# Conditioning products of the first feed-forward: four weight buffers and groups of four, in place of two buffers and pairs

## The chip, the cores and the metric

The kernel runs on one core of one Trainium2 chip. The metric is the device time of one execution in microseconds (us). The kernel before was timed three times; its median stands here, and one more execution was profiled.

## The reference, cut to what matters

One layer of a hybrid decoder on 1024 prompt tokens and 8 x 8 sample tokens, D_MODEL = 1024, D_FF = 2816, all in float32. Nine sequences (one prompt, eight samples) have a conditioning vector c each; from it come shift, scale and gate for three sub-layers:

```python
ada = jax.nn.silu(c) @ w_ada + b_ada          # w_ada: 1024 x 9216
sh1, sc1, g1, shm, scm, gm, sh2, sc2, g2 = split(ada, 9)
h = modulate(rms_norm(x, ln1), sh1, sc1)
x = x + 0.5 * g1 * swiglu(h, w_f1_up, w_f1_down)
h = modulate(rms_norm(x, ln_mix), shm, scm)    # then the mixer, gm
...
h = modulate(rms_norm(x, ln2), sh2, sc2)
x = x + 0.5 * g2 * swiglu(h, w_f2_up, w_f2_down)
```

What changes here is when and how `silu(c) @ w_ada` is computed; the sums are the same.

## The kernel before, in words

The residual `xT` lies transposed in SBUF, 8 tiles of 128 features by 1088 tokens. Every float32 product of the feed-forwards and the mixer is made of three matmuls on a high and a low part (`hh`, `hl`, `wh`, `wl`), written by `split_product`. Tokens go in three chunks of 384, 384 and 320 columns.

A feed-forward is 11 blocks (`NB`) of 256 hidden features (two tiles, f = 0 and 1). A block has six **units** `up(0)` to `up(5)` of 48 matmuls each (one tile f, one chunk c), and three `down(c)`. In a middle block the unit runs over f first (units 0 to 2 have f = 0); in the first and the last block of the first feed-forward it runs by chunk (units 0 and 1 are chunk 0, and so on). A unit waits for the product (`s_a`) of the unit two before it, since it reuses its two banks. ScalarE makes silu and the high parts, VectorE the product and the low parts. In the first block the third norm (chunk 2, tokens 768 on) is still being made while units 0 to 3 run; unit 4 waits for it. In the last block the order is `up(0..2), down(0), up(3), up(4), down(1), up(5), down(2)`, with the next sub-layer's norm laid between.

The 9216 columns of the conditioning sums are 18 **conditioning units** of 512 columns. Seven are made at the start (`ai`, `ai2`, eight matmuls in a row each), the other eleven in the first feed-forward, one per block. A unit is eight matmuls, one for each 128 rows of `w_ada` (a **slice**, 256 KB): `ada_rows(bank, k, w)` multiplies `silu(c)`, padded to 32 columns, by slice k into rows 32q to 32q+31 of the bank, q = k % 4, so the four values of q use four strips of 32 columns of TensorE's array; k < 4 starts the sum in its strip, k >= 4 adds to it. They are float32 matmuls, and the trace has two records for each. `ada_select` (four small matmuls) then adds the four strips up, and VectorE stores the result.

In the blocks the slices come through the two buffers `aws`. `ada_piece` waits for its slice and multiplies it; the code calls it twice behind each of the units 0 to 3: a **pair**. The DMAs are issued on SyncE's queue, in order: six weight tiles of a block (`load_w`, three buffers `ws`, each waits until VectorE has split what the buffer held, `s_wsp`), then the eight slices of the block (`load_ada`, each waits until the matmul that last used the buffer is done, `s_apc`), then the next block's weights.

`tmp` is a scratch area of eight times 384 columns: `tb(0)` to `tb(2)` serve the norms alone, `tb(6)` and `tb(7)` the feed-forward's products.

Of the kernel before, what the change touches and what calls it, by code (L numbers as in the profile page):

```python
# [23 lines left out]
KT = D // P  # L24
# [7 lines left out]
NB = NF // FB  # L32
# [14 lines left out]
AU = 512  # L47
# [78 lines left out]
def program(nc, i, o):  # L126
    es = ExitStack()

    def sem(name):
        return es.enter_context(nc.semaphore(name))  # L130
# [4 lines left out]
    with es:  # L135
# [7 lines left out]
        tmp = sb("tmp", [P, 8 * CMAX])  # L143
# [10 lines left out]
        with ExitStack() as ffn:  # L154
# [4 lines left out]
            with ExitStack() as first:  # L159
                aws = sb("aws", [P, 2, AU], F32, first)  # L160
# [39 lines left out]
        ps = [es.enter_context(nc.psum_tensor(f"bank{b}", [P, 512], F32)) for b in range(8)]  # L200
# [3 lines left out]
        s_cst = sem("constants_loaded"); s_small = sem("small_loaded"); s_ones = sem("ones_set")  # L204
        s_tr = sem("pe_start_transposes"); s_trev = sem("start_transposes_copied")
        s_cs = sem("silu_c_ready")
        s_aw = [sem(f"ada_weights_loaded{k}") for k in range(2)]
        s_apc = sem("ada_piece_used"); s_apf = sem("first_ada_sums"); s_asel = sem("ada_selected"); s_aevc = sem("ada_sums_copied")
        s_ada = sem("ada_unit_stored"); s_coef = sem("norm_coefficients")
        s_ws = [sem(f"weight_loaded{k}") for k in range(NWS)]  # L210
# [40 lines left out]
        def x_rows(t):  # L251
# [2 lines left out]
                return xin[:, t, :]  # L254
            return ws[:, t - 3, :] if t < 6 else tmp[:, D * (t - 6):D * (t - 5)]

        def square(q, k):

            return tb(6 + k % 2) if q < 3 else tb((0, 1, 3, 4)[k % 4])
# [22 lines left out]
        @block.sync  # L282
        def _(sp):
            sp.dma_start(cst[:, :], i["const"]).then_inc(s_cst, 16)
            for t in range(NX):
                src = i["x_prompt"][0, P * t:P * (t + 1), :] if t < 8 else i["x_sample"].rearrange("b t d -> (b t) d")
                sp.dma_start(x_rows(t)[0:P if t < 8 else NS, :], src).then_inc(s_x[t], 16)
            for u in range(4):
                sp.dma_start(ai[:, u, :, :], ada_unit(u)).then_inc(s_ai[u], 16)

            def load_w(n, slot, src):

                if not isinstance(n, int) or n >= NWS:
                    sp.wait_ge(s_wsp, n - NWS + 1)
                sp.dma_start(ws[:, slot, :].rearrange("p (k n) -> p k n", n=P) if len(src.shape) == 3 else ws[:, slot, :],
                             src).then_inc(s_ws[slot], 16)

            def load_ada(n, slot, src):
                if not isinstance(n, int) or n >= 2:
                    sp.wait_ge(s_apc, n - 1)  # L300
                sp.dma_start(aws[:, slot, :], src).then_inc(s_aw[slot], 16)

            def ffn_tiles(up, down, base, b, adas=None):

                srcs = []
                for f in range(FB):
                    for half in range(2):
                        c0 = b * (FB * P) + (F * half + P * f)
                        srcs.append(up[:, bass.ds(c0, P)].rearrange("(k p) n -> p k n", p=P))
                for f in range(FB):  # L310
                    srcs.append(down[bass.ds(b * (FB * P) + P * f, P), :])
                for t, src in enumerate(srcs):
                    load_w(b * 6 + (base + t), (base + t) % NWS, src)
                    if adas == "start" and t == NWS - 1:
                        for u in range(4, AU_FIRST):
                            sp.dma_start(ai2[:, u - 4, :, :], ada_unit(u)).then_inc(s_ai[u], 16)

                        sp.dma_start(o["pool_s"][0, :, 0:HALO - TSEQ, :], i["state_pool"][0, :, TSEQ:HALO, :]).then_inc(s_cp, 16)
                if adas is not None:
                    for k in range(KT):  # L320
                        load_ada(b * KT + k, k % 2,
                                 i["w_ada"][P * k:P * (k + 1), bass.ds(b * AU + AU_FIRST * AU, AU)])

            sp.wait_ge(s_tr, 2 * 6)
            ffn_tiles(i["w_ffn1_up"], i["w_ffn1_down"], W_F1, 0, "start")
            with sp.Fori(1, NB) as b:
                ffn_tiles(i["w_ffn1_up"], i["w_ffn1_down"], W_F1, b, True)

            for g, (kind, c, u) in enumerate(UNITS):
                if g == NU - 3:  # L330
                    sp.wait_ge(m_uc, 1)
                    sp.dma_start(o["pool_p"][0, 0, :, :], rows[0:HALO, :]).then_inc(m_ust, 16)
                    sp.wait_ge(m_uc, 2)
                    sp.dma_start(o["pool_s"][0, :, HALO - TSEQ:HALO, :], rows[NS:2 * NS, :]).then_inc(m_ust, 16)
                    sp.wait_ge(g_s, 16)
                    for j in range(2):
                        sp.dma_start(o["gla_p"][0, 0, 2 * j:2 * j + 2, :, :].rearrange("h d e -> (h d) e"),
                                     S[:, 16 % 3, j, :]).then_inc(m_st, 16)
                load_w(W_MIX + g, (W_MIX + g) % NWS, cols(i["w_in"], PROJ[u][2]) if kind == "p" else cols(i["w_out"], P * u))
                if g == NWS - 1:  # L340
                    sp.wait_ge(s_down[0], 24 * NB)
                    sp.wait_ge(s_act[0], 6 * NB)
                    sp.dma_start(wg[:, :], i["w_gk2"]).then_inc(m_ld, 16)
                    sp.dma_start(wp[:, :, :], i["w_pool"].rearrange("g p n -> p g n")).then_inc(m_ld, 16)
                    sp.dma_start(rows[0:NSEQ * HALO, :], i["state_pool"].rearrange("a b r d -> (a b r) d")).then_inc(m_ld, 16)
                    for j in range(2):
                        sp.dma_start(S0[:, j, :, :], i["state_gla"][0, :, 2 * j:2 * j + 2, :, :]
                                     .rearrange("s h d e -> (h d) s e")).then_inc(m_ld, 16)
            sp.wait_ge(g_s0, NSEQ)
            for j in range(2):  # L350
                sp.dma_start(o["gla_s"][0, :, 2 * j:2 * j + 2, :, :].rearrange("s h d e -> (h d) s e"),
                             S0[:, j, :, :]).then_inc(m_st, 16)
            sp.wait_ge(s_down[0], 24 * NB)
            ffn_tiles(i["w_ffn2_up"], i["w_ffn2_down"], W_F2, 0)
            with sp.Fori(1, NB) as b:
                ffn_tiles(i["w_ffn2_up"], i["w_ffn2_down"], W_F2, b)
            sp.dma_start(lnf[:, :], i["ln_final"].rearrange("(a d) -> a d", a=1).broadcast_to([P, D])).then_inc(s_lnf, 16)
            yp = o["y_p"][0].rearrange("(t p) d -> t p d", p=P)
            for t in range(9):
                sp.wait_ge(s_fo, t + 1)  # L360
                if t < 8:
                    sp.dma_start(yp[t], yst[:, t % NYST, :]).then_inc(s_out[t % NYST], 16)
                else:
                    sp.dma_start(o["y_s"].rearrange("b t d -> (b t) d"), yst[0:NS, t % NYST, :]).then_inc(s_out[t % NYST], 16)
            for k in range(NYST):
                sp.wait_ge(s_out[k], 16 * len(range(k, NX, NYST)))
            sp.wait_ge(m_ust, 32)
            sp.wait_ge(m_st, 64)
            sp.wait_ge(s_cp, 16)
# [3 lines left out]
        def _(pe):  # L373
# [9 lines left out]
            def ada_rows(bank, k, w):  # L383

                q = k % 4
                return pe.matmul(bank[32 * q:32 * q + 32, :], csT[:, k, :], w, start=(k < 4), stop=(k >= 4))  # L386

            def ada_piece(n, k, slot):
                pe.wait_ge(s_aw[slot], n * 64 + 16 * (k // 2 + 1))
                ada_rows(ps[7], k, aws[:, slot, :]).then_inc(s_apc, 1)  # L390

            def ada_select(bank):

# [11 lines left out]
            def ffn(which, base, b, q0, adas, first, last):  # L405
# [4 lines left out]
                def up(u):  # L410
# [16 lines left out]
                    if first and which == 1 and u == 0:  # L427
                        ones_sum(q0 + 2, CHN[2])
                    if adas:
                        if u < 4:  # L430
                            if u == 0:
                                pe.wait_ge(s_ada, b + AU_FIRST)
                            ada_piece(b, 2 * u, 0)
                            ada_piece(b, 2 * u + 1, 1)

                def down(c):
                    if c == 0:
# [294 lines left out]
        def _(act):  # L732
# [10 lines left out]
            def norm_squares(q, c, k_from=0, k_to=KT):  # L743
                n = CHN[c]
                for k in range(k_from, k_to):
                    depth = 2 if q < 3 else 4
                    if k >= depth or 0 < q < 3:
                        act.wait_ge(n_add, KT * q + k - depth + 1)
                    elif q:
                        act.wait_ge(n_lo, KT * q)  # L750
                    act.activation(square(q, k)[:, 0:n], xT[:, k, CH0[c]:CH0[c] + n], ACT.Square).then_inc(n_sq, 1)
# [26 lines left out]
            def ffn(which, base, b, first, last):  # L778
                for u in range(3 * FB):
# [16 lines left out]
                        norm_high(6 * which + 2, 2, LATE[u], LATE[u + 1])  # L796
                    if last and which == 0 and u == 3:
                        act.wait_ge(s_xacc[0], 24 * (NB - 1) + KT)
                        norm_squares(3, 0)
                    if last and which == 0 and u == 4:  # L800
                        norm_rsqrt(3, 0)
# [708 lines left out]
```

## Time and profile before

| what | value |
|---|---|
| median of 3 runs | 2152.92 us (2151.82 to 2154.35) |
| profiled execution, its own time | 2158.94 us |
| its span, first to last instruction | 2157.2 us |
| mean granted TensorE clock | 0.976 of full |
| TensorE busy (matmuls) | 2081.7 us, 97% of the span |
| VectorE busy | 1030.4 us, 48% |
| ScalarE busy | 551.5 us, 26% |
| DMA, mean over the span | 74 GB/s |

A busy TensorE isn't TensorE at its best: matmuls overlap, and their modelled ends make the records longer than the distance between starts. Distances between starts tell more. The profiled execution is 6.0 us slower than the median; differences are made on its rows and carried to the median.

### The profile page before, as it was taken

The page shows a single profiled execution, that of the slowest core. Times are in us where ns is not written, and L with a number is a line of the kernel's source. Part 1 is how long each engine was busy: PE and PEld are TensorE (multiplying, and loading weights), DVE is VectorE, ACT ScalarE, POOL GpSimd, SP SyncE. Part 2 cuts the span into 40 slices and gives each one's busy share as a digit, 9 for nine tenths or more (in the row PEclk, how much of TensorE's full clock was granted, in tenths as well). Part 3 has the DMA queues.
Part 4 walks back from the last instruction along what each step waited for, and adds up shares of the span by engine and source line. Part 5 has one row for each costly group of instructions (what it writes and reads, how often), then busy time and mean ns, then how long its engine had stood idle before and what let it go on. Part 6 is the DMA issues. An engine that isn't in the chain of part 4 may idle for free.

```text
span 2157.2 us, 31934 instructions
## 1 busy us (share of the span) xinstructions
PE 2081.7 (97%) x12627; PEld 1978.7 (92%) x12627; DVE 1030.4 (48%) x2060; ACT 551.5 (26%) x893; POOL 120.7 (6%) x139
## 2 busy tenths in 40 slices
PE   6899999999999999989999898999999999999997
PEld 3699999999999999978898888999999999999996
DVE  4753343344244334347666776544424443344336
ACT  2512111111111211245545553411121112111213
POOL 3100000000000000110303311100000000000000
PEclk7899999999999999999999998999999999999998
DMA  9323212212212321133343334111111111111102
GB/s 351 119 63 90 67 49 88 78 39 78 78 53 63 97 59 49 50 98 98 98 108 98 108 89 115 57 39 59 39 40 40 56 39 49 47 40 39 58 1 83
DMA packets 204050, 160.15 MB, mean 74 GB/s; under 512 B 5378, under 2 KB 177273, under 8 KB 203977
## 3 DMA queue, kind: packets, MB, share of 16 engines
q1 hardware_dynamic: 203821, 159.16, 24.6%
q8 instruction: 44, 0.72, 0.1%
q14 instruction: 21, 0.17, 0.0%
q10 hardware_dynamic: 164, 0.09, 0.0%
HBM read 153.43 MB, written 5.91 MB: 74 GB/s over the span
## 4 chain that ended last, share of the span: by engine, by line
PE 85%; DVE 7%; ACT 3%; issue 2%; POOL 1%; DMA 1%; SPq 0%; POOLq 0%; DVEq 0%; ACTq 0%
PE bank L380 79%; PE bank L386 2%; DVE tmp L1066 1%; DVE mwl L1051 1%; POOL tmp L996 1%; DMA ai<-in_w_ada 1%; DVE hl L1086 1%; PE bank L395 1%; DVE yst L1203 1%; DMA ws<-in_w_ffn_up 0%; DVE xT L1113 0%; ACT mwh L741 0%; PE bank L610 0%; PE bank L605 0%; ACT wh L741 0%
## 5 line engine op out<-in xcount | busy, mean ns | idle before, releaser
L380 PE MATMUL bank<-hh,wh 128*128 128x384 f32 (+1 forms) x2112 | 697.6, 330 | 3.5 <-DVE tmp L1140 1.7
L380 PE MATMUL bank<-hl,wh 128*128 128x384 f32 (+1 forms) x2112 | 692.0, 328 | 0.0
L380 PE MATMUL bank<-hh,wl 128*128 128x384 f32 (+1 forms) x2112 | 691.5, 327 | 0.0
L380 PEld LDWEIGHTS bank<-hh,wh 128*128 128x128 f32 x2112 | 397.4, 188 | 40.4 <-issue 36.0
L1140 DVE TENSOR_TENSOR tmp<-tmp,bank 128x384 f32<-128x384 f32 x132 | 70.2, 532 | 735.2 <-ACT tmp L785 735.2
L380 PEld LDWEIGHTS bank<-hl,wh 128*128 128x128 f32 x2112 | 397.5, 188 | 0.4 <-issue 0.2
L380 PEld LDWEIGHTS bank<-hh,wl 128*128 128x128 f32 x2112 | 397.4, 188 | 0.0
L785 ACT ACTIVATE tmp<-bank 128x384 f32<-128x384 f32 x132 | 62.4, 473 | 1201.7 <-PE bank L380 1201.6
L1113 DVE SCALAR_TENSOR_TENSOR xT<-bank,ada,xT 128x384 f32<-128x384 f32 (+1 forms) x552 | 310.9, 571 | 101.8 <-PE bank L380 99.3
L380 PE MATMUL bank<-ah,wh 128*128 128x384 f32 (+1 forms) x1056 | 346.4, 328 | 4.4 <-DVE al L1142 2.3
L380 PE MATMUL bank<-al,wh 128*128 128x384 f32 (+1 forms) x1056 | 344.4, 326 | 0.0
L380 PE MATMUL bank<-ah,wl 128*128 128x384 f32 (+1 forms) x1056 | 344.4, 326 | 0.0
L380 PE MATMUL bank<-hh,mwh 128*128 128x384 f32 (+1 forms) x600 | 209.4, 349 | 13.6 <-DVE mwl L1051 8.0
L380 PEld LDWEIGHTS bank<-ah,wh 128*128 128x128 f32 x1056 | 198.8, 188 | 6.6 <-DVE xT L1118 2.8
L380 PE MATMUL bank<-hl,mwh 128*128 128x384 f32 (+1 forms) x600 | 200.1, 334 | 0.0
L380 PE MATMUL bank<-hh,mwl 128*128 128x384 f32 (+1 forms) x600 | 200.0, 333 | 0.0
L380 PEld LDWEIGHTS bank<-al,wh 128*128 128x128 f32 x1056 | 198.9, 188 | 0.0
L380 PEld LDWEIGHTS bank<-ah,wl 128*128 128x128 f32 x1056 | 198.8, 188 | 0.0
L1051 DVE TENSOR_TENSOR wl<-ws,wh 128x1024 fp32r<-128x1024 f32 x132 | 158.2, 1225 | 19.0 <-ACT wh L741 18.9
L380 PEld LDWEIGHTS bank<-hh,mwh 128*128 128x128 f32 x600 | 115.9, 193 | 23.8 <-DVE mwl L1051 12.1
L1051 DVE TENSOR_TENSOR mwl<-ws,mwh 128x1024 fp32r<-128x1024 f32 x75 | 93.1, 1243 | 93.3 <-ACT mwh L741 93.3
L741 ACT ACTIVATE wh<-ws 128x1024 fp32r<-128x1024 f32 x132 | 131.7, 1044 | 5.9 <-DMA ws<-in_w_ffn_up 5.9
(172 smaller groups left out, 1500.3 us busy)
## 6 DMA issues: line engine op xcount, KB each, us to landing
ws<-in_w_ffn_up SPq DMA_DIRECT2D x88, 512.0 KB, 4.7
ws<-in_w_in SPq DMA_DIRECT2D x51, 512.0 KB, 3.9
ws<-in_w_ffn_down SPq DMA_DIRECT2D x44, 512.0 KB, 4.3
aws<-in_w_ada SPq DMA_DIRECT2D x88, 256.0 KB, 2.8
ai<-in_w_ada SPq DMA_DIRECT2D x7, 2048.0 KB, 18.2
ws<-in_w_out SPq DMA_DIRECT2D x24, 512.0 KB, 3.8
out_y_p<-yst SPq DMA_DIRECT2D x8, 512.0 KB, 2.6
xin<-in_x_prompt SPq DMA_DIRECT2D x3, 512.0 KB, 6.3
```

What stands on the lines that cost most here:

```text
L380: mm = pe.matmul(out, l(k), r(k), start=(k == 0 and a == 0), stop=(k == depth - 1 and a == 2))
L386: return pe.matmul(bank[32 * q:32 * q + 32, :], csT[:, k, :], w, start=(k < 4), stop=(k >= 4))
L395: mm = pe.matmul(bank[:, 10 * a:10 * a + 10], aev[:, P * a:P * (a + 1)], cst[:, C_SEL:C_SEL + 10], start=True, stop=True)
L741: act.activation(dst, ws[:, slot, :], ACT.Copy).then_inc(s_whi, 1)
L785: act.activation(tb(6)[:, 0:n], ps[2 * (u % 2)][:, 0:n], ACT.Silu).then_inc(s_silu[which], 1)
L996: gp.tensor_tensor(tb(2)[:, 0:n], tb(2)[:, 0:n], square(q, k)[:, 0:n], ALU.add).then_inc(n_add, 1)
L1051: dve.tensor_tensor(dst, ws[:, slot, :], high.bitcast(F32), ALU.subtract).then_inc(s_wsp, 1)
L1066: ins = dve.scalar_tensor_tensor(out=yb[:, 0:m], in0=xT[:, k, CH0[c]:CH0[c] + m], scalar=co[:, k, 0:1], in1=R[:, 0:m], op0=ALU.mult, op1=A ...
L1086: ins = dve.scalar_tensor_tensor(out=hl[:, k, CH0[c]:CH0[c] + m], in0=yb[:, 0:m], scalar=sh[:, k, 0:1], in1=hh[:, k, CH0[c]:CH0[c] + m].bi ...
L1113: ins = dve.scalar_tensor_tensor(out=xs, in0=bank[:, 0:m], scalar=ada[:, gain + k, 0:1], in1=xs, op0=ALU.mult, op1=ALU.add)
L1140: dve.tensor_tensor(tb(7)[:, 0:n], tb(6)[:, 0:n], ps[2 * (u % 2) + 1][:, 0:n], ALU.mult).then_inc(s_a[which], 1)
L1203: ins = dve.scalar_tensor_tensor(out=yst[0:w, t % NYST, 512 * a:512 * (a + 1)], in0=turned(t, a)[0:w, :], scalar=r[:, 7:8], in1=lnf[0:w, 5 ...
```

## The change

Two more slice buffers are cut from the first 1024 columns of `tmp`. The eight products of a block are issued as two groups of four (`ada_pieces`), each behind a wait for its four slices: behind units 0 and 2, in the first block behind units 2 and 4. In the first block SyncE waits with the slices until the third norm's factor is made (`n_v` at 3), as that norm uses the same columns; in the last block ScalarE waits for all products ahead of the next norm's squares.

```diff
-        s_aw = [sem(f"ada_weights_loaded{k}") for k in range(2)]
+        s_aw = [sem(f"ada_weights_loaded{k}") for k in range(4)]
...
+        def aw(slot):
+
+            return aws[:, slot, :] if slot < 2 else tmp[:, AU * (slot - 2):AU * (slot - 1)]
...
             def load_ada(n, slot, src):
-                if not isinstance(n, int) or n >= 2:
-                    sp.wait_ge(s_apc, n - 1)
-                sp.dma_start(aws[:, slot, :], src).then_inc(s_aw[slot], 16)
+                if not isinstance(n, int) or n >= 4:
+                    sp.wait_ge(s_apc, n - 3)
+                sp.dma_start(aw(slot), src).then_inc(s_aw[slot], 16)
...
                 if adas is not None:
+                    if adas == "start":
+                        sp.wait_ge(n_v, 3)
                     for k in range(KT):
-                        load_ada(b * KT + k, k % 2,
+                        load_ada(b * KT + k, k % 4,
...
-            def ada_piece(n, k, slot):
-                pe.wait_ge(s_aw[slot], n * 64 + 16 * (k // 2 + 1))
-                ada_rows(ps[7], k, aws[:, slot, :]).then_inc(s_apc, 1)
+            def ada_pieces(n, half):
+                for slot in range(4):
+                    pe.wait_ge(s_aw[slot], n * 32 + 16 * (half + 1))
+                for slot in range(4):
+                    ada_rows(ps[7], 4 * half + slot, aw(slot)).then_inc(s_apc, 1)
...
                     if adas:
-                        if u < 4:
-                            if u == 0:
+                        turn = (2, 4) if first else (0, 2)
+                        if u in turn:
+                            if u == turn[0]:
                                 pe.wait_ge(s_ada, b + AU_FIRST)
-                            ada_piece(b, 2 * u, 0)
-                            ada_piece(b, 2 * u + 1, 1)
+                            ada_pieces(b, turn.index(u))
...
                         act.wait_ge(s_xacc[0], 24 * (NB - 1) + KT)
+                        act.wait_ge(s_apc, NB * KT)
                         norm_squares(3, 0)
```

TensorE in a middle block, from behind unit 0 to the start of unit 2, in the kernel before (line 386 is a product of the conditioning, line 380 a product of a unit, of whose 48 rows only ends are shown):

```order
L389 ISA [waits ada_unit_stored]
L386 MATMUL bank<-aws,csT 32x512 [waits ada_weights_loaded0]
L386 MATMUL bank<-aws,csT 32x512 [waits ada_weights_loaded1]
L380 MATMUL bank<-hh,wh 128x384 [waits act_product1]
...
L380 MATMUL bank<-hh,wl 128x384
L389 REGISTER_ALU
L386 MATMUL bank<-aws,csT 32x512 [waits ada_weights_loaded0]
L386 MATMUL bank<-aws,csT 32x512 [waits ada_weights_loaded1]
L421 REGISTER_ALU
L380 MATMUL bank<-hh,wh 128x320 [waits act_product1]
```

The same place in the changed kernel (line 392 is the conditioning product now, line 386 that of a unit):

```order
L396 ISA [waits ada_unit_stored]
L392 MATMUL bank<-aws,csT 32x512 [waits ada_weights_loaded2,ada_weights_loaded3,ada_weights_loaded1,ada_weights_loaded0]
L392 MATMUL bank<-aws,csT 32x512
L392 MATMUL bank<-tmp,csT 32x512 x2
L386 MATMUL bank<-hh,wh 128x384 [waits act_product1]
...
L386 MATMUL bank<-hh,wl 128x384
L429 REGISTER_ALU
L386 MATMUL bank<-hh,wh 128x320 [waits act_product1]
```

The four products stand together behind one row with all four waits, and unit 2 follows unit 1 with nothing between.

SyncE's queue at the end of the first block's loads, before:

```order
L295 DMA ws<-in_w_ffn_down 128x1024 [waits weight_split] x2
L301 DMA aws<-in_w_ada 128x512 x2
L301 DMA aws<-in_w_ada 128x512 [waits ada_piece_used] x6
L326 UNCONDITIONAL_BRANCH
```

And in the changed kernel:

```order
L299 DMA ws<-in_w_ffn_down 128x1024 [waits weight_split] x2
L305 DMA aws<-in_w_ada 128x512 [waits norm_rsqrt_refined]
L305 DMA aws<-in_w_ada 128x512
L305 DMA tmp<-in_w_ada 128x512 x2
L305 DMA aws<-in_w_ada 128x512 [waits ada_piece_used] x2
L305 DMA tmp<-in_w_ada 128x512 [waits ada_piece_used] x2
L332 UNCONDITIONAL_BRANCH
```

Four slices wait for the third norm where two waited for nothing, and four, not six, for products.

## Rows read from the trace of the kernel before

**Rows 1.** The page: its first line, and the chain by engine.
```profile
span 2157.2 us, 31934 instructions
...
PE 85%; DVE 7%; ACT 3%; issue 2%; POOL 1%; DMA 1%; SPq 0%; POOLq 0%; DVEq 0%; ACTq 0%
```

**Rows 2.** Chain that ended last, one block: start us, us, what.
```profile
267.85 23.90 PE bank L380 x144
...
316.31 0.98 PE bank L386 x4
317.29 8.68 PE bank L380 x48
...
326.96 7.23 PE bank L380 x48
...
335.17 8.54 PE bank L380 x48
...
344.69 0.38 PE bank L380
```

**Rows 3.** All instructions on the slice buffers: ns min/median/max, first and last start.
```profile
L386 PE MATMUL bank<-aws,csT x176: 592/605/617, 83.3 to 891.8; 128*32 128x512 f32 x176
L301 SPq DMA_DIRECT2D aws<-in_w_ada x88: 328/333/786, 70.8 to 875.1; - x88
...
DMA to landing us min/median/max: 2.6/2.8/4.6
```

**Rows 4.** Timeline of TensorE around a pair: start us, us, then the instruction.
```profile
315.45 0.34 PE L380 MATMUL bank<-hh,wl 128*128 128x384 f32 x1
...
315.97 0.34 PE L380 MATMUL bank<-hh,wl 128*128 128x384 f32 x1
316.24 1.05 PE L386 MATMUL bank<-aws,csT 128*32 128x512 f32 x4
317.23 0.45 PE L380 MATMUL bank<-hh,wh 128*128 128x384 f32 x1
317.51 0.34 PE L380 MATMUL bank<-hl,wh 128*128 128x384 f32 x1
```

**Rows 5.** Timeline of TensorE from unit 4 to unit 5 of the block.
```profile
352.89 0.34 PE L380 MATMUL bank<-hh,wl 128*128 128x384 f32 x1
353.07 0.31 PE L380 MATMUL bank<-hh,wh 128*128 128x320 f32 x1
```

**Rows 6.** Windows, products of line 386: us, PE busy, PEld busy, PEclk, DMA share, GB/s.
```profile
23.20:27.00 3.80, 3.64 (x16) 0.68 (x16) 0.50 1.05 388
45.14:45.80 0.66, 0.61 (x8) 0.00 (x0) 0.99 1.06 397
```

**Rows 7.** Timeline of TensorE at the end of the fourth conditioning unit.
```profile
45.13 0.62 PE L386 MATMUL bank<-ai,csT 128*32 128x512 f32 x4
```

**Rows 8.** Windows: us, PE, PEld, DVE, ACT, POOL busy, PEclk, DMA share, GB/s.
```profile
335.20:343.60 8.40, 8.40 (x48) 8.19 (x48) 0.49 (x1) 0.47 (x1) 0.00 (x0) 1.00 0.82 233
```

**Rows 9.** Chain that ended last, in the last block.
```profile
892.40 7.26 PE bank L380 x48
...
899.68 0.45 ACT tmp L785
```

**Rows 10.** Timeline of TensorE in the first block; brackets: idle before, releaser.
```profile
102.42 1.05 PE L386 MATMUL bank<-aws,csT 128*32 128x512 f32 x4
105.22 0.44 PE L380 MATMUL bank<-hh,wh 128*128 128x384 f32 x1 [1.75 <-DVE tmp L1140]
...
113.74 1.05 PE L386 MATMUL bank<-aws,csT 128*32 128x512 f32 x4
115.37 0.42 PE L380 MATMUL bank<-hh,wh 128*128 128x320 f32 x1 [0.58 <-DVE hl L1089]
```

**Rows 11.** Timeline of VectorE in the first block: the third norm's factor.
```profile
97.66 0.49 DVE L1106 SCALAR_TENSOR_TENSOR tmp<-tmp 128x320 f32<-128x320 f32 x1
```

**Rows 12.** The page, DMA issues: count, KB each, median us to landing.
```profile
ai<-in_w_ada SPq DMA_DIRECT2D x7, 2048.0 KB, 18.2
```

## The prediction

> **What bounds the kernel now.** I read the page first: the chain that ended last runs through TensorE for 85% of the span [rows 1]. So the change counts where it shortens or stalls TensorE's own row of work, and I followed the chain through one ordinary block of the first feed-forward. There it never leaves TensorE [rows 2]: a unit of up-products (48 matmuls: 8.68, 7.23 or 8.54 us by width and place), a pair of conditioning products (0.98 us), the next unit, the next pair. The reader is to see that the pairs lie in the chain with nothing beside them. The profile shows 176 records of them [rows 3]: 11 blocks, four pairs, two matmuls each, two records per matmul.
>
> What a pair costs is more than its 0.98 us. In the timeline, matmuls of 384 columns follow each other every 0.173 us (0.52 us over three, [rows 4]). From the last start of unit 0 to the pair is 0.27 us, from the pair to the next unit's first matmul 0.99, from that to its second 0.28. So 1.54 us pass where two ordinary steps take 0.35: **a pair costs 1.19 us**, of which 0.20 are its two edges. A boundary between units with no pair costs nothing: 352.89 to 353.07, the ordinary step [rows 5].
>
> **What four together cost.** The trace before has groups of four already, in the start: the eight matmuls of one conditioning unit go out on row strips 0 to 3 of the bank, then 0 to 3 again. At half clock (0.50) all 16 records take 3.64 us [rows 6]. If only two could run at a time, they would be four pairs, each twice its 0.98 at half clock, 7.8 us in all; 3.64 is less than two pairs. At full clock there is one sample: the last four records of the unit at 45 us, one in each strip, took 0.62 us at a granted clock of 0.99 [rows 6, 7]. One record alone, from the pairs, is 0.605 us [rows 3]. So four side by side cost 0.02 us more than one, and the group of four should cost what the pair costs: 1.19 + 0.02 = 1.21 us. Bounds: nothing more than the pair below; above, four that run as two pairs one after the other, 1.19 + 0.98 = 2.17. I take the sample, since it is the same operation, bank and shape at the same clock.
>
> A rule of the Trainium skill speaks against so smooth a sum: "TensorE: Matmul & The Clock Gate", section "Measured speedup vs the span model", gives 3.07 times for four strips of 32 rows and 2.38 for three strips of 32 columns, so strips would share imperfectly. By that, as an estimate, four would last 4/3.07 = 1.30 times one, a group 0.29 us longer than its 0.98, and over 21 groups the time some 6 us later than mine. The trace agrees with it less than with full sharing: the sample has 0.62 against 0.605, that is 1.02 times.
>
> **The waits.** A group now waits for four slices ahead of its first matmul, where a pair waited one slice ahead of each. The first pair of a block has one wait more than the others (for the bank) and yet its front edge is the 0.27 us of [rows 4], with all its waits in it. I price the two added waits at nothing: the TensorE queue works them off under the running unit. If that cover is gone, they cost at most the whole front edge each, 0.10 us, so 0.20 a group.
>
> **The nine middle blocks.** Order before: units 0 to 3, a pair behind each. After: a group behind unit 0, a group behind unit 2. Two pairs go (2 x 1.19 = 2.38), two stay as groups (2 x 0.02 more): 2.34 us a block, 21.1 in nine. Unit 1 runs at a step of 0.177 instead of 0.173 (8.68 us against 8.54 for unit 3, [rows 2]); I don't know why, so I leave it, and up to 0.14 us a block may go with the change.
>
> Are the slices there? Those of group 1 are asked for during the block before, as soon as its second group is done and the weights ahead of them in the SyncE queue have gone out: tens of us early. Those of group 2 are asked for when group 1 ends, and wanted two units later, 8.68 + 7.23 less edges, some 15.5 us. Four issues at 0.33 and a landing of at most 4.6 us make 5.9 [rows 3]. The next block's weights stand behind the slices in that queue; before, they went out only after the pair behind unit 2, now after group 1, so 16 us earlier. They then move while the slices do; in the stretch where three weight loads flow the engines are 0.82 busy at 233 GB/s [rows 8], and the 2.5 MB of four slices and three weights need 11 us at that rate. Hidden.
>
> **The last block.** The same pairs go, behind units 1 and 3. TensorE carries the chain to the end of unit 4 at 899.66, and only there passes to ScalarE [rows 9]. All that follows starts from that: 2.34 us. ScalarE's added wait, before the squares of the next norm, is for group 2, done since before the first down-products; it costs nothing, and if it did, that norm would be late.
>
> **The first block.** Here the pairs are free already. Behind the pair at 102.42 TensorE stands 1.75 us for VectorE's product, behind the pair at 113.74 another 0.58 for the last piece of the third norm [rows 10]; both are ScalarE's and VectorE's own sequence, no end of TensorE's releases them. So dropping the pairs behind units 0, 1 and 3 gives nothing. The second group now stands behind unit 4, where TensorE has no more waits: **1.21 us lost**. The first group, behind unit 2, has its slices asked for only after the third norm's factor (the operation at 97.66, so 98.2, [rows 11]); with four issues and a landing of 2.6 to 4.6 us they are in at 102.1 to 104.1, and the group ends by 105.3, about when unit 3 may start (105.22). Were it a microsecond later, the 0.58 and the dropped 1.19 ahead of unit 4 absorb it. The next block's weights stand behind the products after unit 2 in the queue, as before, now with two more slices ahead of them (0.33 each) and at most 1.3 us of the group's delay; they are wanted after unit 4, past 122.
>
> **Sum.** 21.1 + 2.3 - 1.2 = 22.2 us. The profiled execution took 2158.94 us (span 2157.2 and 1.7 around it), so 2136.7 on its scale; the median shown is 6.0 lower, so 2152.92 - 22.2 = **2130.7 us**, 1.0% faster.
>
> **Rivals.** (a) *Strips share in part at full clock.* The half-clock unit can't speak for full clock, where four slices are read at twice the rate, and the 0.62 is one sample with no other products behind it. Midway between full sharing and two at a time, a group has 0.49 more; 21 groups lie on the path (18, 2 and 1), 10.3 us: gain 11.9, 2141.0. The page's rule above points this way. (b) *Four run as two pairs*, so that the change doesn't do what it says: a middle block goes from 4.76 to 4.34, the nine and the last gain 4.2, the first loses 2.17: gain 2.0, 2150.9, no difference that can be measured (0.2%, 4.3 us, is about the least a measurement of this kernel can tell). Against it, the 3.64 us. (c) *The slices of group 2 come late*, and the time ends slower: TensorE stands behind unit 2 of each block. It eats the whole gain when the last slice lands 15.5 + 2.3 = 17.8 us after group 1, and each microsecond beyond costs 10; landing in 20 us would give 2152.9 + 10 x 2.2 = 2175. For it: 2 MB loads at the start took 18.2 us to land [rows 12], and slices and weights now go out in one burst. Against it: 1 MB of slices goes first, and 4.6 us is the longest any slice took so far.
>
> **Chances and range.** The forecast, gain 18 to 25: 0.87. (a) and dearer waits (0.20 x 21 = 4.2 us less), gain 5 to 18: 0.08. (b) 0.03. (c) 0.02. Faster by over 0.2% 0.95, within 0.2% 0.03, slower 0.02. Ends of the range: no extra for four (0.4) and unit 1 at the ordinary step (1.4) make 2128.9, the runs' own spread of 1.4 makes 2127.5; dearer waits (4.2) and a fifth of (a) (2.1) make 2137.
>
> **What would show it.** A group: eight records in about 1.05 to 1.1 us, chain piece 0.98 to 1.05, next unit 0.28 after. The block's period falls from 76.84 us (267.85 to 344.69, [rows 2]) to 74.5. Units 1 and 2, and 3 and 4, without a gap. In the first block a group ahead of unit 3 that ends before 105.3, and unit 4 still starting at about 115.4 for VectorE. SyncE's weight loads right behind unit 0. The forecast is wrong if groups take 1.4 us or more, if TensorE shows idle time ahead of a group, or if the last block gives its 2.3 us back in the norm chain behind 899.66.

## The result, and the profile after

The changed kernel takes 2129.63 us, median of 4 runs (2128.25 to 2131.81); the kernel before, with one run more, 2153.64. The ratio is 0.9887, interval 0.987 to 0.9904: 24 us less (21 to 28 by the interval), where 22.2 were forecast and 2130.7 was the time. Measured again later, the ratio was 0.9897 (0.9881 to 0.9912).

The page's first line and its chain, after:

```profile
span 2128.8 us, 31958 instructions
...
PE 84%; DVE 8%; ACT 3%; issue 2%; DMA 2%; POOL 1%; SPq 1%; POOLq 0%; DVEq 0%; ACTq 0%
```

TensorE still carries it, as in [rows 1]. One block of the chain (start us, us, what), beside [rows 2]:

```profile
253.11 0.99 PE bank L392 x8
254.11 32.22 PE bank L386 x192
286.32 0.79 PE bank L403 x8
287.12 23.77 PE bank L386 x144
310.89 1.00 PE bank L392 x8
311.89 15.57 PE bank L386 x96
327.46 0.99 PE bank L392 x8
```

Two pieces of conditioning products are left, x8 where there was x4, at 0.99 and 1.00 us where the pair had 0.98. The block lasts 74.35 us (253.11 to 327.46) against 76.84: **2.49 less**. Units 1 and 2 are one piece of 15.57. The timeline of TensorE around a group, beside [rows 4]:

```profile
310.56 0.34 PE L386 MATMUL bank<-hh,wl 128*128 128x384 f32 x1
310.82 0.62 PE L392 MATMUL bank<-aws,csT 128*32 128x512 f32 x2
310.84 0.62 PE L392 MATMUL bank<-tmp,csT 128*32 128x512 f32 x2
311.28 0.60 PE L392 MATMUL bank<-aws,csT 128*32 128x512 f32 x2
311.29 0.60 PE L392 MATMUL bank<-tmp,csT 128*32 128x512 f32 x2
311.82 0.45 PE L386 MATMUL bank<-hh,wh 128*128 128x384 f32 x1
312.11 0.34 PE L386 MATMUL bank<-hl,wh 128*128 128x384 f32 x1
```

Four records start within 0.02 us, one for each product; the next four, their second records, 0.45 later. Four records side by side are called a **pass** below. The front edge is 0.26, the pair's 0.27. 312.11 less 310.56 is 1.55 us, where the pair had 1.54. SyncE's queue in that block:

```profile
312.05 1.03 SPq L305 DMA_DIRECT2D aws<-in_w_ada  x2
313.33 0.91 SPq L305 DMA_DIRECT2D tmp<-in_w_ada  x2
314.84 26.57 SPq L299 DMA_DIRECT2D ws<-in_w_ffn_up  x4
```

Four slices go out behind the first group and the weights right after them. The first block, TensorE (brackets: idle before, releaser), beside [rows 10], and then two windows, ahead of its first group and during it (us, busy time of PE, PEld, DVE, ACT, POOL, then PEclk, DMA share, GB/s):

```profile
98.03 0.34 PE L386 MATMUL bank<-hh,wl 128*128 128x384 f32 x1
102.18 1.07 PE L392 MATMUL bank<-aws,csT 128*32 128x512 f32 x2 [3.81 <-DMA tmp<-in_w_ada]
...
103.01 1.09 PE L392 MATMUL bank<-aws,csT 128*32 128x512 f32 x2
...
113.77 0.41 PE L386 MATMUL bank<-hh,wh 128*128 128x320 f32 x1 [0.46 <-DVE hl L1098]
```

```profile
94.00:102.00 8.00, 4.37 (x26) 4.05 (x24) 6.57 (x23) 3.73 (x9) 0.00 (x0) 0.99 0.42 131
102.00:104.00 2.00, 1.82 (x8) 0.23 (x8) 1.26 (x4) 1.37 (x3) 0.00 (x0) 0.50 0.00 0
```

TensorE stands 3.81 us for the slices, the granted clock is 0.50 (1.2 GHz) when they come, and the group takes 1.86 us. It costs nothing all the same: unit 4 starts 40.78 us after unit 0 (72.99 to 113.77), before 40.77 (74.60 to 115.37), both times when VectorE's last piece of the norm is there. But only 0.46 us of that cover is left in this trace. The same rows in a second trace of the changed kernel (the run with the changed kernel once more, below):

```profile
101.51 0.62 PE L392 MATMUL bank<-aws,csT 128*32 128x512 f32 x2 [1.26 <-DMA tmp<-in_w_ada]
...
102.80 0.44 PE L386 MATMUL bank<-hh,wh 128*128 128x384 f32 x1 [0.22 <-DVE tmp L1149]
...
112.94 0.41 PE L386 MATMUL bank<-hh,wh 128*128 128x320 f32 x1 [1.56 <-DVE hl L1098]
```

Here TensorE stands only 1.26 us, the granted clock stays at 1.00, and 1.56 us of cover are left. That TensorE waits for the slices in this place is the kernel's; how long, and whether the clock falls, differs between executions.

The last block's chain, beside [rows 9]:

```profile
849.17 1.00 PE bank L392 x8
850.17 24.06 PE bank L386 x144
...
874.25 0.45 ACT tmp L793
```

### The profile page after: what moved, and what is told of

Its sections match the earlier page's. It is cut to its first block, busy times and chain, and to the rows that moved or that the text cites. A ratio compares the mean times of both kernels' runs of the same rounds, so it can differ in the third digit from the quotient of the medians.

```text
span 2128.8 us, 31958 instructions
## 1 busy us (share of the span) xinstructions
PE 2046.9 (96%) x12627; PEld 1968.8 (92%) x12627; DVE 1030.6 (48%) x2060; ACT 551.6 (26%) x893; POOL 120.9 (6%) x139
## 4 chain that ended last, share of the span: by engine, by line
PE 84%; DVE 8%; ACT 3%; issue 2%; DMA 2%; POOL 1%; SPq 1%; POOLq 0%; DVEq 0%; ACTq 0%
PE bank L386 80%; DVE tmp L1075 1%; PE bank L392 1%; DVE mwl L1060 1%; DMA ai<-in_w_ada 1%; POOL tmp L1005 1%; DVE hl L1095 1%; DVE yst L1212 1%; DVE xT L1122 1%; PE bank L403 1%; DMA ws<-in_w_ffn_up 1%; ACT mwh L749 0%; PE bank L618 0%; PE bank L613 0%; ACT wh L749 0%
```

## Where the time went

By the starts in the two traces: unit 0 of the first block starts 1.61 us earlier (ahead of all that was changed); from unit 4 of the first block to unit 0 of the second, 38.76 becomes 39.95, **1.19 lost**; from there to the end of unit 4 in the last block, ten blocks' length, 745.53 becomes 720.51, **25.02 gained**; behind it another 2.97 in mixer and second feed-forward, which the change does not touch. That last stretch took 1257.5 us before and 1254.6 after; in the changed kernel's second trace it took 1257.3, and in all the traces of the runs below 1252.0 to 1257.4, whatever the order of the products. So the 2.97 are a difference between executions. What belongs to the change is 25.02 - 1.19 = 23.8 us; the medians say 24.0, nearer than their interval would promise.

## The experiments

**Pairs again, with the four buffers.** The buffers and the queue as changed, the products as before:

```diff
-            def ada_pieces(n, half):
-                for slot in range(4):
-                    pe.wait_ge(s_aw[slot], n * 32 + 16 * (half + 1))
-                for slot in range(4):
-                    ada_rows(ps[7], 4 * half + slot, aw(slot)).then_inc(s_apc, 1)
+            def ada_pieces(n, part):
+                for k in (2 * part, 2 * part + 1):
+                    pe.wait_ge(s_aw[k % 4], n * 32 + 16 * (k // 4 + 1))
+                    ada_rows(ps[7], k, aw(k % 4)).then_inc(s_apc, 1)
...
-                        turn = (2, 4) if first else (0, 2)
+                        turn = (2, 3, 4, 5) if first else (0, 1, 2, 3)
```

> Four buffers and the changed queue order, but the eight products go out as four pairs again: behind units 0 to 3, in the first block behind units 2 to 5. My theory (the gain is two boundaries of 1.19 us a block; buffers and queue order are worth nothing): a middle block takes 76.7 to 76.9 us as before, the first block loses some 2.4 us (two pairs behind units 4 and 5), time 2154 to 2157 us. Rival (the gain comes from the slices and the next weights going out earlier): blocks of about 74.4 us and 2130 to 2134 us. Unit 1's slow step of 0.177 us: if it follows from a pair behind unit 0, it is back; if from when slices or weights move, it stays gone.

2155.08 us, ratio to the kernel before 1.0009 (0.9997 to 1.0021). Its chain:

```profile
239.41 0.98 PE bank L392 x4
240.39 8.68 PE bank L386 x48
249.07 0.98 PE bank L392 x4
250.06 7.23 PE bank L386 x48
```

```profile
120.26 0.98 PE bank L392 x4
...
128.49 0.98 PE bank L392 x4
```

The middle blocks are those of before, 8.68 us of unit 1 included, and the first block loses its two pairs behind units 4 and 5 (41.13 us from unit 4 to the next block instead of 38.76). Buffers and queue order alone give nothing; the rival is out.

**Four products in two strips.**

```diff
                 for slot in range(4):
-                    ada_rows(ps[7], 4 * half + slot, aw(slot)).then_inc(s_apc, 1)
+                    q, k = slot % 2, 4 * half + slot
+                    pe.matmul(ps[7][32 * q:32 * q + 32, :], csT[:, k, :], aw(slot),
+                              start=(k < 2), stop=(k >= 6)).then_inc(s_apc, 1)
```

> The changed kernel with its groups of four in two strips of the array instead of four (products 0 and 2, 1 and 3 share a strip; the conditioning sums of these eleven units are wrong by the two strips that hold old values). My theory (four products cost what two cost because four strips run side by side): a group takes 0.99 + 0.86 = 1.85 us, 21 groups lie on the path, so 18 us more than the changed kernel, about 2148 us. Rival (only the number of boundaries counts, a group is run-in and edges whatever the strips): group about 1.0 us and 2130 us.

2148.76 us, ratio 0.9974 (0.9963 to 0.9985). Its chain has the groups at 1.84 us:

```profile
237.29 1.84 PE bank L399 x8
239.14 15.55 PE bank L386 x96
254.69 1.84 PE bank L399 x8
```

That is 0.85 more for each group: four passes of two records each, where there were two of four. 21 times it are 17.9 us, and the two ratios are 0.0087 apart, 18.7 us. Without the four strips some 18 of the 24 us are lost, and the few that stay are what fewer boundaries give by themselves. A strip of the array and its rows of the bank go together in these products, so the run doesn't tell which of the two the products wait for.

**The first group twice.**

```diff
+                if half == 0:
+                    for slot in range(4):
+                        ada_rows(ps[7], slot, aw(slot))
                 for slot in range(4):
-                    ada_rows(ps[7], 4 * half + slot, aw(slot)).then_inc(s_apc, 1)
+                    pe.matmul(ps[7][32 * slot:32 * slot + 32, :], csT[:, 4 * half + slot, :], aw(slot),
+                              start=False, stop=(half == 1)).then_inc(s_apc, 1)
```

> The changed kernel with the four products of the first group issued twice in a row in every block (their part of the sums is doubled). My theory (a boundary is 0.33 us of edges and run-in, and 0.43 us for each of two passes that four products share): 0.86 us more a block, ten blocks on the path, the first hidden under VectorE: 8.6 us more than the changed kernel, about 2138 us. Rival (the two edges are small change and a group costs its whole 1.2 us as body): 12 us more, about 2142. Rival (products without new slices ride free in the queue): under 3 us.

2140.44 us, ratio 0.9936 (0.9921 to 0.9951), 0.0039 to 0.0049 over the changed kernel's two ratios, 8 to 11 us. The chain gives it sharply:

```profile
237.47 1.00 PE bank L392 x8
238.47 0.86 PE bank L401 x8
...
254.88 0.99 PE bank L401 x8
```

Four more products at the same boundary cost 0.86 us, two passes of 0.43; so of a group's 1.20 us 0.86 are passes, 0.20 edges, and 0.14 are left over, called run-in here (a remainder, not seen by itself). The chain puts out the first rival (1.2 us as body) and the second (a free ride); the medians alone would not exclude the first.

**The first block's second group, one unit earlier.**

```diff
-                        turn = (2, 4) if first else (0, 2)
+                        turn = (2, 3) if first else (0, 2)
```

> The changed kernel with the first block's second group behind unit 3 instead of unit 4. My theory (behind unit 3 TensorE stands still for VectorE anyway, 0.46 us in the changed kernel's trace): unit 4 starts some 0.5 us later against unit 0, the 1.2 us behind unit 4 go, net 0.7 us less from the start of block 0 to the start of block 1: 80.0 instead of 80.7. Rival (the slices of the second group aren't there by then): TensorE idle ahead of the group, no gain. Time within 0.1% of the changed kernel.

Start of block 0 to start of block 1: 79.88 us, against 80.73 in the changed kernel's first trace and 80.01 in its second (below). Unit 4, TensorE:

```profile
112.03 0.62 PE L392 MATMUL bank<-aws,csT 128*32 128x512 f32 x2
...
113.02 0.42 PE L386 MATMUL bank<-hh,wh 128*128 128x320 f32 x1
```

Unit 4 follows the group without idle time, so the group holds it up; behind unit 4 38.77 us are left to the next block, 1.18 less. The size fits, but the first 40 us differ by up to 0.7 us between traces of one kernel, so the net of 0.7 is not told apart from that. Nor is this trace's first block undisturbed: the granted clock is 0.50 from 102 to 105 us, and unit 3 takes 9.95 us. The one run took 2126.8 us.

**Another first block.** Pairs behind units 0 and 1 in the two old buffers, the last four products as a group behind unit 2. Of the load side, which is not shown, SyncE's wait for the norm now stands ahead of the last two slices alone, and the counts that later groups wait for are shifted to match:

```diff
...
-                        turn = (2, 4) if first else (0, 2)
-                        if u in turn:
-                            if u == turn[0]:
-                                pe.wait_ge(s_ada, b + AU_FIRST)
-                            ada_pieces(b, turn.index(u))
+                        if u == 0:
+                            pe.wait_ge(s_ada, b + AU_FIRST)
+                        if first and u < 2:
+                            for k in (2 * u, 2 * u + 1):
+                                pe.wait_ge(s_aw[k % 2], 16 * (u + 1))
+                                ada_rows(ps[7], k, aw(k % 2)).then_inc(s_apc, 1)
+                        elif u in (0, 2):
+                            ada_pieces(b, u // 2)
```

> The changed kernel with another first block: pairs behind units 0 and 1 in the two old buffers, which need not wait for the norm, and one group of four behind unit 2. My theory: all three lie where TensorE stands still for VectorE later, so the first block costs what it did before the change, 79.5 us from the start of block 0 to that of block 1 instead of 80.7, 1.2 us less than the changed kernel; the idle time for slices ahead of the group falls from 3.8 to about 1.5 us and the clock stays up. Rival (the pairs push unit 2 back until the group ends after VectorE is ready): no gain. In time 0.06%, too little to tell by the median alone.

> The changed kernel once more, on the chip of these runs, beside the one with the other first block. Same ratio to the kernel before as at first, 0.989; 22.2 to 24 us less.

Beside each other on one chip: 2131.82 us (ratio 0.9894, 0.9879 to 0.9909) and, for the changed kernel again, 2132.54 (0.9897). The times don't tell them apart. The timeline does:

```profile
103.83 0.34 PE L392 MATMUL bank<-hh,wl 128*128 128x384 f32 x1
104.09 0.62 PE L398 MATMUL bank<-aws,csT 128*32 128x512 f32 x2
...
105.31 0.44 PE L392 MATMUL bank<-hh,wh 128*128 128x384 f32 x1 [0.15 <-DVE tmp L1158]
```

```profile
115.46 22.67 PE bank L392 x144
```

The group stands behind unit 2 with no idle time (I had expected 1.5 us) and the granted clock is 1.00 from 90 to 116 us; it stayed there in the changed kernel's second trace too, so the clock doesn't tell the two apart. From unit 4 (115.46) to the next block are 38.75 us, where both traces of the changed kernel have 39.95: the 1.2 us are back. From block 0 to block 1 are 79.51, as before the change, against 80.73 and 80.01. This is the version I would keep, though its gain is below what the median can show.

**The slow unit.** In a middle block of the kernel before, unit 1 takes 8.68 us between two pairs and unit 3, as wide and also between two, 8.54. Four runs ask what it hangs on.

Pairs behind units 1 to 4 in the middle blocks, on the kernel before:

```diff
-                        if u < 4:
-                            if u == 0:
+                        at = u if first or last else u - 1
+                        if 0 <= at < 4:
+                            if at == 0:
                                 pe.wait_ge(s_ada, b + AU_FIRST)
-                            ada_piece(b, 2 * u, 0)
-                            ada_piece(b, 2 * u + 1, 1)
+                            ada_piece(b, 2 * at, 0)
+                            ada_piece(b, 2 * at + 1, 1)
```

> The kernel before, with the pairs of the middle blocks behind units 1 to 4 instead of 0 to 3. Question: the step of 0.177 us in unit 1 (8.68 us against 8.53), which is gone in the changed kernel. If it belongs to the unit between the first and the second pair of a block, it moves to unit 2 (7.23 becomes about 7.36) and unit 1 runs at 0.173. If it belongs to unit 1 and what ScalarE and VectorE do beside it, it stays there. Time within 0.1% of before either way.

2155.82 us in one run. Neither: unit 4 is the slow one (8.68), units 2 and 3 are 7.25 and 8.53.

Splits of the down-weights one unit later, on the kernel before, for ScalarE and VectorE alike:

```diff
-                    if u == 0:
+                    if u == (0 if first or which else 1):
```

> The kernel before, with the splitting of the two down-weight tiles (ScalarE's high part, VectorE's low part) done behind unit 1 instead of unit 0 in all blocks of the first feed-forward but the first. Question as in the run with the pairs moved, where the step of 0.177 us went from unit 1 to unit 4, a unit with pairs on both sides during which two weight tiles are split. If the splitting is needed for it, the slow unit is now unit 2 (7.23 becomes 7.36) and unit 1 falls to 8.54; if not, unit 1 stays at 8.68. Time within 0.1% of before.

2151.25 us in one run; unit 1 stays at 8.68. It is not the splitting of the down-weights.

Pairs behind units 0, 1, 3 and 4, on the kernel before:

```diff
-                        if u < 4:
+                        turn = (0, 1, 2, 3) if first or last else (0, 1, 3, 4)
+                        if u in turn:
+                            at = turn.index(u)
...
-                            ada_piece(b, 2 * u, 0)
+                            ada_piece(b, 2 * at, 0)
```

> The kernel before, with the pairs of the middle blocks behind units 0, 1, 3 and 4. Only units 1 and 4 then lie between two pairs, and both are chunk 1 (tokens 384 to 767), as was each slow unit of a middle block so far. If lying between two pairs makes a unit of chunk 1 slow, units 1 and 4 both take 8.68 us; if only one unit of a block can be slow, one does. Time within 0.1% of before.

2153.97 us in one run. Its chain has two slow units in the block:

```profile
239.90 8.68 PE bank L380 x48
...
249.56 15.57 PE bank L380 x96
...
266.11 8.68 PE bank L380 x48
```

The changed kernel with the second group behind unit 1:

```diff
-                        turn = (2, 4) if first else (0, 2)
+                        turn = (2, 4) if first else (0, 1)
```

> The changed kernel with the second group of every block but the first behind unit 1 instead of unit 2, so that unit 1 lies between two groups. If the slow step comes from products on both sides of unit 1, it is back (8.68 us instead of 8.44 plus the edge of 0.1, a block of 74.5 us instead of 74.35, 1.5 us in all) and the 0.16 us a block that the change gave beyond my sum come from leaving unit 1's end free. If it comes with pairs alone, unit 1 takes 8.54. The second group's slices must land within one unit of 8.4 us instead of 15.5; by 5.9 us they do, with no idle time ahead of the group. Time 2130 to 2133 us.

2128.89 us, a little under the expected time; the ratio of 0.9886 (0.9864 to 0.9909) is the changed kernel's. Its chain:

```profile
237.11 1.00 PE bank L392 x8
238.10 8.54 PE bank L386 x48
246.64 1.00 PE bank L392 x8
```

No idle time ahead of the second group though its slices have one unit to land, and unit 1 between two groups takes 8.54. So in middle blocks a unit of chunk 1 is slow exactly when a pair stands on either side of it (units 1 and 4, never units 2 and 3), and groups of four don't do it there. This is no rule for the other blocks. In the last block of the kernel before, unit 1 is slow and is chunk 0:

```profile
855.22 8.68 PE bank L380 x48
```

And unit 3 of the last block has the step of 0.177 in every trace, in the changed kernel too, where the chain above shows it inside a piece of 24.06 us with no conditioning product in it. The changed kernel's first trace has it in unit 3 of the first block as well, behind a group and ahead of none. Two rows of each, the last block first:

```profile
858.53 0.34 PE L386 MATMUL bank<-hh,wh 128*128 128x384 f32 x1
...
866.83 0.34 PE L386 MATMUL bank<-hh,wl 128*128 128x384 f32 x1
```

```profile
105.55 0.34 PE L386 MATMUL bank<-hh,wl 128*128 128x384 f32 x1
...
112.97 0.34 PE L386 MATMUL bank<-hh,wl 128*128 128x384 f32 x1
```

In the last block 47 steps take 8.30 us, in the first 42 steps take 7.42, both 0.177 each. In the second trace of the same kernel unit 3 of the first block has the ordinary step: 103.07 to 111.05, 46 steps of 0.173. So the slow step needs no pair beside the unit, and the order of the instructions alone doesn't settle it; what does, none of these runs shows.

## Why the prediction was right

- **A boundary costs 1.19 us, with two products or four.** Right: 1.54 us from row to row with a pair, 1.55 with a group; 0.01 us for the two more products, where 0.02 were put. The one sample at full clock that it rested on was a good one: a group's piece of the chain is 1.01 to 1.02 times a pair's. The Trainium skill ("TensorE: Matmul & The Clock Gate", "Measured speedup vs the span model") gives 3.07 times for four strips of rows and 2.38 for three strips of columns. The trace does not agree with the 1.30 times that the prediction made of it as an estimate: 0.62 us beside 0.605 [rows 3, 7] are 1.02 times. By the span model of the Trainium skill's same section, some 4 ns for each tile more, two tiles more over two passes would be 16 ns, an estimate by that page. The 10 to 20 ns seen agree with that, as far as rows of 10 ns can tell.
- **The waits for four slices are free.** Right on the path: the front edge is 0.26 us with four waits, no more than the pair's 0.27, and no middle block has idle time ahead of a group, even with half the time to land.
- **Middle blocks 2.34 us, last block the same.** The mechanism is right, the size 6% short: 2.49 to 2.50. The missing term is unit 1: its 0.14 us went with the change in each block, which I had left out of the sum and kept in the range without a mechanism; its cause is still open. The other 0.02 are the two groups, put at 0.02 more than a pair and measured at 0.01. Ten times 0.16 is the 1.6 us between 22.2 and 23.8.
- **First block 1.21 us lost.** Right, 1.19. That the first group and its slices hide under VectorE was right too, with less to spare than I wrote. The slices landed when the prediction has them: 102.18 us is 103.8 on the clock of the kernel before, whose unit 0 starts 1.61 later, and 102.1 to 104.1 were named. What it left out is that unit 2 ends some 2.5 us earlier when the pairs behind units 0 and 1 are gone, so TensorE stands: 3.81 us in one trace, with a group of 1.86 us at a granted clock of 0.50, and 1.26 in the other. The cover it named, 0.58 and the dropped 1.19, paid for it.
- **The signs of being wrong.** Two of the three that the prediction names did appear, a group of 1.4 us or more and idle time ahead of a group, both in the first block alone. They cost nothing, since VectorE holds unit 4 there. As written, the signs did not say that they count only where TensorE carries the chain.
- **The rivals.** Strips sharing in part (a): the groups' 0.99 to 1.00 us leave no room for its 0.49. Four as two pairs (b): the two-strip run shows what that costs, 1.84 us a group in place of 0.99. It would have been a little cheaper than the prediction's price: 0.86 more, where a second pair's whole 0.98 was put. Late slices (c): the run with one unit between the groups shows that the 7 us of unit 2 can be spared.
- **The range.** Its ends, 2127.5 and 2137, are gains of 25.4 and 15.9, while the chance of 0.87 is put on gains of 18 to 25; 24 lies in both.

## What to carry to other kernels

When TensorE is the bound, price a short intruder from the last start before it to the second start after it, against the ordinary step: here 0.98 us of chain were 1.19 us of time. Narrow products in separate strips were worth collecting until all four strips were filled, since four cost what two cost; beyond that each further four paid their passes, 0.86 us, and would save only a boundary's edges and run-in, 0.33. And before moving such work, look whether it lies under another engine's time: the one place where it was free, the first block, is the one place where moving it lost.

## What the runs showed of the hardware

- Edges: going from full-width products to strips and back takes about 0.10 us at each side, whether two, four or eight products stand between. The Trainium skill ("TensorEngine Tiling (Array Packing)", "Key Properties") says that a change of tiling mode drains TensorE. The 0.10 us could be such a drain, but no run here separates it from the waits at the same place.
- A step of 0.177 us in place of 0.173 through a whole unit: in middle blocks only in a unit of chunk 1 between two pairs, in the last block of the changed kernel in unit 3 with no conditioning product beside it, and in unit 3 of its first block in one trace but not in the other. Moving the splits of the down-weights left it as it was, and so did the changed buffers and queue with pairs. Its cause stays open.
- The granted clock in the first block: after waits for slices of 3.81 us (the changed kernel) and 4.08 (the first group twice) it was 0.50 when the group came. After 2.43 (second group behind unit 3) and 2.13 (groups behind units 0 and 1 in the other blocks) the group's records still took 0.60 to 0.70 us, and the clock was 0.50 in the unit behind it. After 1.26, in the changed kernel's second trace, it stayed at 1.00; in the kernel before, with waits of 1.75 and 0.58 us in that place, the window from 90 to 115 us has 1.00 throughout.
